# Output projection of an MLA layer: five tiles of B powers in the heads, weight tiles rounded ahead of the tables, x scaled by ScalarE

## The chip, the cores and the metric

The kernel runs on one core of a Trainium2 chip. The metric is device time in microseconds of one execution, the median over several runs. TensorE (PE) multiplies; VectorE (DVE), ScalarE (ACT) and GpSimd (POOL) work elementwise; SyncE (SP) issues most transfers. ScalarE and GpSimd issue transfers too, each on a queue of its own. All five engines run their own instruction streams in order and wait on semaphores.

## The reference

Two blocks run one after the other on 512 tokens of width 1024. The first is a gated MLP beside an RWKV-7 scan; the second has two layers, an MLA attention layer (16 heads, 512 latent and 256 context tokens) and an S5 state-space layer. The change lies at the seam of the two layers:

```python
v = jnp.einsum('bnhc,chv->bnhv', o_lat, w_uv).reshape(b, n, MLA_WIDTH)
return (v * jax.nn.silu(gate)) @ w_out          # the output projection of MLA
...
x = _layernorm(DEEPNORM_ALPHA * x + gt[:, None] * y_lat, ln_g[i], ln_b[i])   # alpha = sqrt(2) here
...
lam_bar = jnp.exp(lam_dt)                       # S5: powers of lam_bar times B and C, and
powers = jnp.exp(lam_dt[None] * jnp.arange(1, S5_CHUNK + 1, ...))   # tables of cosines and sines
```

## The kernel before

The kernel is one program with the order of each engine's work written out by hand. Its stages here are the 16 attention heads (about 640 to 1091 us), the output projection (to about 1229 us), the layer norm `ln2` (to about 1270 us) and the S5 layer. Work that S5 needs later is spread over engines that have room in the stages before it.

*Projection, TensorE.* `mla_out_steps_pe` makes eight output rows of 128 channels by 768 tokens. Each row m takes two weight tiles, 2m and 2m+1, of 128x1024. Weights and values are each split into a rounded part and a rest, so that a step of 128 channels is six matmuls of 384 columns, and a tile 48. Row 0 is begun inside the last head. Row m needs its tiles (`mla_out_w`, "rest") and the PSUM that row m-2 left (`residual2`, m-2).

*Weight tiles.* SP loads tile i into a ring of six slots when TensorE has freed one; a tile uses two slots, so three tiles fit. ScalarE rounds it (`mla_out_w_act`, L2946), VectorE subtracts the rounded part (`mla_out_w_dve`, L2954).

*Tables, ScalarE.* `table_act` makes sixteen tables: it loads angles from memory (384 KB, L2273), makes absolute values, sines and cosines (L2283, L2285, L2287) and stores the table (768 KB, L2289), both transfers on ScalarE's own queue. There are two buffers: the angles of m+1 go where table m-1 was, so their load waits for store m-1. In `mla_out_act` the rounding of tile i+2 and the tables alternate.

*Powers, VectorE.* A tile of B powers is six steps over 128x1024 (L2400). GpSimd stores it (1 MB) and loads the `b_bar` of the tile after next (128 KB). Four tiles are made in the heads (`b_pow_early_dve`, four steps in each head from head 9), eleven beside the projection (`b_pow_beside_dve`); the sixteenth comes later. In the heads VectorE's order is written out by pairs of score units: softmax maxima, normalisations (L2738, L2740), the gated product (L2849) that waits for `up_values` of TensorE (L2638), and steps of powers between them.

*Residual, VectorE.* In `mla_out_dve`, x and the context (h2) are multiplied by `ALPHA_2` (L3024) and each finished row is added with its gate (L3009); GpSimd sums the rows for `ln2` (L389).

*End of the stage.* SP waits for all tables to be stored (L4060), then loads the first `b_bar` and the first two halves of `c_pow` (L3977, L3983). TensorE's lag matmuls of S5 (L3258), ahead of the sums of `ln2` (L383), wait for these and for row 6's residual.

Of the kernel before, what the change touches and what calls it, by code (L numbers as in the profile page):

```python
# [14 lines left out]
ALU = mybir.AluOpType  # L15
ACT = mybir.ActivationFunctionType
# [50 lines left out]
CTX_AHEAD = 3  # L67
LATE_C_POW = 10
LATE_HEAD = 3
EARLY_B_POW = 4  # L70
B_POW_HEAD = 9
B_POW_A_HEAD = 4

MASKS = ["ident", "ones", "block_ones", "dup"]
CHUNK_MASKS = ["diag2_lower", "diag2_upper", "incl_upper", "strict_upper",
# [108 lines left out]
def build(nc, io, known):  # L184
# [6 lines left out]
    with memory:  # L191
# [2078 lines left out]
        def angle_load_act(act, m):  # L2270
            if m >= 2:
                act.wait_ge(table_stored[m % 2], 16 * (m // 2))
            act.dma_start(table_made[:, m % 2, N_TABLE // 2:N_TABLE], io["angle"][m]).then_inc(angle_loaded[m % 2], 16)  # L2273

        def table_act(act, m):

            if m == 0:
                angle_load_act(act, 0)
            if m + 1 < KE:
                angle_load_act(act, m + 1)  # L2280
            cosine, sine = table_made[:, m % 2, 0:N_TABLE // 2], table_made[:, m % 2, N_TABLE // 2:N_TABLE]
            act.wait_ge(angle_loaded[m % 2], 16 * (m // 2 + 1))
            nc.scalar.activation(cosine, sine, ACT.Abs).then_inc(act_done, 1)  # L2283
            act.wait_ge(act_done, act_count.up())
            nc.scalar.activation(sine, sine, ACT.Sin, scale=6.283185).then_inc(act_done, 1)  # L2285
            act_count.up()
            nc.scalar.activation(cosine, cosine, ACT.Sin, bias=eps[:, 4:5], scale=-6.283185).then_inc(act_done, 1)  # L2287
            act.wait_ge(act_done, act_count.up("s5", "table", m))
            act.dma_start(io["table"][m], table_made[:, m % 2, :]).then_inc(table_stored[m % 2], 16)  # L2289

        def tables_pool(pool):
            pool.wait_ge(*at("s5", "parameters"))
# [110 lines left out]
        def b_pow_early_dve(dve, a, b):  # L2403

            for n in range(a, b):
                if 0 <= n < STEPS_B_POW * EARLY_B_POW:
                    b_pow_dve(dve, n // STEPS_B_POW, n % STEPS_B_POW, b_pow_made, b_bar_read, pool_tmp)
# [426 lines left out]
        def head_dve(dve, h):  # L2834
# [37 lines left out]
            for pair in range(3):  # L2872
                if pair == 2 and h > 0:
                    gated(h - 1)
                softmax_dve(dve, n + 2 * pair)
                softmax_dve(dve, n + 2 * pair + 1)
                normalize_dve(dve, n + 2 * pair)
                if pair == 2 and h + 1 < HEADS:
                    q_abs_low_of(h + 1)
                if pair == 1 and late_here:  # L2880
                    c_pow_steps_dve(dve, late + 1, late + 3)
                if pair == 1 and h == HEADS - 1:
                    for k in range(1, 5):
                        gate2_low_dve(dve, k)
                if pair == 2 and h == HEADS - 1:
                    gate2_low_dve(dve, 5)
                if pair == 1:
                    b_pow_early_dve(dve, early + 1, early + 2)
                normalize_dve(dve, n + 2 * pair + 1)
                if pair == 0 and late_here:  # L2890
                    c_pow_steps_dve(dve, late, late + 1)
                if pair == 0:
                    b_pow_early_dve(dve, early, early + 1)
                if pair == 2:
                    b_pow_early_dve(dve, early + 2, early + 4)
                if pair == 0 and h >= HEADS - 2:
                    mla_out_w_dve(dve, h - (HEADS - 2))
                if pair == 0 and h == HEADS - 1:
                    gate2_low_dve(dve, 0)
                if pair == 2 and h == HEADS - 1:  # L2900
                    for k in range(6, 10):
                        gate2_low_dve(dve, k)
# [11 lines left out]
        def gate2_high_act(act, k):  # L2914

            act.wait_ge(*at("gated", k))
            if k == 0:
                act.wait_ge(*at("kr_copied"))
            if k == 1:
                act.wait_ge(*at("s5", "c_pow", KE - 1))  # L2920
            if k == 3:
                act.wait_ge(*at("q_pos", HEADS - 1))
            if k == 4:
                act.wait_ge(*at("scores", UNITS * (HEADS - 1) - 1))
            if k == 7:
                act.wait_ge(c_late_stored, 16 * (KE - LATE_C_POW))
            if k == 10:
                act.wait_ge(*at("scores", UNITS * HEADS - 1))
            if k == 14:
                act.wait_ge(*at("up_values", HEADS - 1))  # L2930
                act.wait_ge(*at("turned", UNITS * HEADS - 1))
            nc.scalar.activation(rounded(gate2_high[k]), gate2[:, k, :], ACT.Copy).then_inc(act_done, 1)
            act_count.up("gate2", "high", k)
# [50 lines left out]
        def mla_out_pe(pe):  # L2984
            mla_out_steps_pe(pe, 0, 14, KE)
            for m in range(1, KD):
                mla_out_steps_pe(pe, m, 0, KE)

        def mla_out_act(act):
            gate2_high_act(act, KE - 1)  # L2990
            made = 0
            for i in range(2 * KD):
                mla_out_w_act(act, i + 2)
                while made < min(KE, i + 2):
                    table_act(act, made)
                    made += 1

        B_POW_BESIDE = KE - 1 - EARLY_B_POW
        B_POW_A_SLOT = -(-STEPS_B_POW * B_POW_BESIDE // (2 * KD - 1))
# [1 line left out]
        def mla_out_dve(dve):  # L3001
            v = nc.vector
            for k in range(KE - 2, KE):
                gate2_low_dve(dve, k)
            h3_gain_dve(dve)
            def residual(m):
                dve.wait_ge(*at("mla_out", m))
                for i, (a, b) in enumerate(((0, CTX), (CTX, TC))):
                    v.scalar_tensor_tensor(out=h2[:, m, a:b], in0=mla_out_part(m, a, b), scalar=mods[0][:, 2 * KD + m, i:i + 1],  # L3009
                                           in1=h2[:, m, a:b], op0=ALU.mult, op1=ALU.add).then_inc(dve_done, 1)  # L3010
                    dve.wait_ge(dve_done, dve_count.up("residual2", m))
                dve_count.mark("ln2", "z", m)

            for m in range(KD):
                first = 2 * m * B_POW_A_SLOT
                mla_out_w_dve(dve, 2 * m + 2)
                b_pow_beside_dve(dve, first, first + 2)
                if m > 0:
                    residual(m - 1)
                b_pow_beside_dve(dve, first + 2, first + B_POW_A_SLOT)  # L3020
                mla_out_w_dve(dve, 2 * m + 3)
                if m == 0:
                    dve.wait_ge(x_back, 2 * 16)
                v.tensor_scalar(h2[:, m, :], h2[:, m, :], ALPHA_2, None, ALU.mult).then_inc(dve_done, 1)  # L3024
                dve.wait_ge(dve_done, dve_count.up())
                b_pow_beside_dve(dve, first + B_POW_A_SLOT, first + 2 * B_POW_A_SLOT)
            residual(KD - 1)

        sq2 = gate2[:, 0:KD, :]
# [1317 lines left out]
```

## Time and profile before

| | us |
|---|---|
| median of 3 runs (2104.47 to 2109.67) | 2104.88 |
| profiled execution, its time | 2106.93 |
| profiled execution, span | 2105.2 |
| TensorE busy | 1979.7 (94%) |
| VectorE busy | 1520.4 (72%) |
| ScalarE busy | 909.1 (43%) |
| GpSimd busy | 521.8 (25%) |

The busy time of an engine is a sum over stages with different limits. What an edit in one stage is worth is read from the chain of waits there: followed back from the last instruction, it names what each step waited for last. Rows name an engine, the line of the kernel and the tiles (out<-in). An engine's name with a q is its sequencer or the queue of its transfers.

### The profile page before, as it was taken

The numbers are of one execution on the slowest core, as the hardware profiler recorded it, in microseconds if no ns is written. First come the engines' busy times: TensorE is split into PE (matmuls) and PEld (weight loads), VectorE is DVE, ScalarE is ACT, GpSimd is POOL, SyncE is SP. The second block draws the span as 40 slices with busy tenths as digits, with TensorE's granted clock in tenths as the row PEclk, the third lists the DMA queues.
The fourth block names the chain that finished last, engine by engine and source line by source line (L and its number), as shares of the span: only waits on it lengthen the run. The fifth ranks groups of instructions, "written<-read, shape, count | busy, mean of one in ns | idle before, by whom it ended". The sixth has DMA issues, their size and how long they took to land.

```text
span 2105.2 us, 42824 instructions
## 1 busy us (share of the span) xinstructions
PE 1979.7 (94%) x17574; PEld 1616.2 (77%) x17574; DVE 1520.4 (72%) x2111; ACT 909.1 (43%) x1532; POOL 521.8 (25%) x419
## 2 busy tenths in 40 slices
PE   7999898899999999999998979999999899999996
PEld 6787787787886566555578957888877799999885
DVE  3366665368994688788868966888893798898844
ACT  3335543334324444444454456555443543443423
POOL 2553221140015999300001221111121111111000
PEclk9999999899999999999999989999999999999998
DMA  9221333332452122111138866999975423333321
GB/s 367 81 96 65 123 144 142 126 131 85 160 190 86 69 87 91 66 63 56 73 134 302 315 230 171 306 308 310 326 232 180 135 96 111 101 101 111 141 90 40
DMA packets 127506, 317.89 MB, mean 151 GB/s; under 512 B 12128, under 2 KB 59104, under 8 KB 120912
## 3 DMA queue, kind: packets, MB, share of 16 engines
q1 hardware_dynamic: 112032, 243.14, 34.3%
q0 software_dynamic: 10672, 53.14, 7.0%
q10 hardware_dynamic: 4608, 18.88, 2.4%
q8 instruction: 140, 2.29, 0.4%
q14 instruction: 54, 0.44, 0.1%
HBM read 238.69 MB, written 76.41 MB: 150 GB/s over the span
## 4 chain that ended last, share of the span: by engine, by line
PE 76%; DVE 9%; DMA 5%; ACT 5%; issue 4%; POOL 1%; SPq 0%; ACTq 0%; DVEq 0%; POOLq 0%
PE psum L523 15%; PE psum L3761 13%; PE psum L2016 7%; PE psum L3185 6%; PE psum L2631 5%; DMA made_table<-table_made 4%; PE psum L2594 3%; PE psum L1195 3%; PE psum L2606 3%; PE psum L3355 2%; PE psum L336 2%; PE psum L3305 2%; PE psum L3414 2%; PE psum L2682 1%; PE psum L2620 1%
## 5 line engine op out<-in xcount | busy, mean ns | idle before, releaser
L3185 PE MATMUL psum<-h,u_w 128*128 128x256 f32 (+1 forms) x768 | 157.8, 351 | 7.1 <-DVE h L3115 5.1
L523 PE MATMUL psum<-h_split,in_w 128*128 128x512 f32 x600 | 139.0, 391 | 1.5 <-POOL in_w L512 1.5
L3185 PEld LDWEIGHTS psum<-h,u_w 128*128 128x128 f32 x768 | 119.1, 192 | 26.4 <-issue 11.5
L3718 POOL TENSOR_TENSOR ring<-ring 128x1024 f32<-128x1024 f32 x16 | 54.2, 3386 | 318.7 <-DVE xT L3712 318.7
L523 PEld LDWEIGHTS psum<-h_split,in_w 128*128 128x128 f32 x600 | 111.9, 188 | 27.2 <-ACT prev L859 2.1
L512 POOL TENSOR_TENSOR u_w<-ring,u_w 128x512 fp32r<-128x512 f32 x42 | 54.2, 1291 | 272.8 <-ACT u_w L500 236.7
L505 DVE TENSOR_TENSOR w_split<-ring,w_split 128x512 fp32r<-128x512 f32 x54 | 40.7, 755 | 84.4 <-ACT w_split L500 84.2
L2016 PE MATMUL psum<-x_high,ring_split 128*128 128x512 f32 x272 | 101.1, 393 | 0.0
L2631 PE MATMUL psum<-area,ckv_tm 128*128 128x512 f32 (+1 forms) x256 | 100.4, 545 | 0.0
L2729 DVE TENSOR_REDUCE early<-psum 128x1 f32<-128x768 f32 (+1 forms) x96 | 74.8, 780 | 31.8 <-PE psum L2606 29.1
L512 POOL TENSOR_TENSOR in_w<-ring,in_w 128x512 fp32r<-128x512 f32 x50 | 78.0, 1560 | 79.1 <-ACT in_w L500 76.9
L523 PE MATMUL psum<-split,w_split 128*128 128x512 f32 x384 | 89.4, 396 | 4.5 <-DVE w_split L505 4.5
L3761 PE MATMUL psum<-split,w_split 128*128 128x256 f32 x688 | 89.4, 283 | 1.3 <-ACT w_split L3732 1.3
L523 PEld LDWEIGHTS psum<-split,w_split 128*128 128x128 f32 x384 | 73.5, 192 | 20.2 <-DVE w_split L505 4.7
L2763 ACT ACTIVATE area<-psum 128x768 f32<-128x768 f32 x64 | 52.0, 812 | 82.9 <-PE psum L2620 81.9
L2631 PEld LDWEIGHTS psum<-area,ckv_tm 128*128 128x128 f32 x256 | 47.4, 190 | 51.3 <-issue 48.9
L3761 PEld LDWEIGHTS psum<-split,w_split 128*128 128x128 f32 x688 | 85.4, 191 | 1.5 <-ACT w_split L3732 1.5
L3761 PE MATMUL psum<-split,x_high 128*128 128x256 f32 x592 | 77.4, 284 | 2.5 <-DVE x_high L3740 2.5
L2016 PE MATMUL psum<-ctx_high,ring_split 128*128 128x256 f32 x272 | 78.3, 288 | 0.0
L500 ACT ACTIVATE w_split<-ring 128x512 fp32r<-128x512 f32 x54 | 34.1, 632 | 101.6 <-PE psum L523 99.0
L3761 PEld LDWEIGHTS psum<-split,x_high 128*128 128x128 f32 x592 | 72.8, 188 | 3.8 <-DVE x_high L3740 2.9
L2016 PE MATMUL psum<-h_low,ring_split 128*128 128x256 f32 (+1 forms) x272 | 70.1, 340 | 0.0
(527 smaller groups left out, 5271.4 us busy)
## 6 DMA issues: line engine op xcount, KB each, us to landing
ring<-in_s_glu SPq DMA_DIRECT2D x64, 512.0 KB, 3.3
ring<-in_w_mod SPq DMA_DIRECT2D x48, 512.0 KB, 5.3
c_pow<-made_c_pow SPq DMA_DIRECT2D x32, 576.0 KB, 5.1
ring<-in_s_in SPq DMA_DIRECT2D x32, 512.0 KB, 6.8
b_pow<-made_b_pow SPq DMA_DIRECT2D x15, 1024.0 KB, 10.4
ring<-in_w_in SPq DMA_DIRECT2D x25, 512.0 KB, 3.3
made_table<-table_made ACTq DMA_DIRECT2D x16, 768.0 KB, 4.7
table<-made_table SPq DMA_DIRECT2D x32, 384.0 KB, 6.4
```

The lines of the kernel that those rows point to most:

```text
L512: nc.gpsimd.tensor_tensor(rounded(buffer(u, 1)), source(u), buffer(u, 0), ALU.subtract).then_inc(pool_done, 1)
L523: ins = nc.tensor.matmul(out, rounded(buffer(u, w)[:, ks]), values(x, k), start=(first and k == 0 and n == 0), stop=(last and k == UNIT_K ...
L1195: ins = nc.tensor.matmul(psum[half(odd), b, a + tt * CHUNK:a + (tt + 1) * CHUNK], lhs(half(odd), tt), rhs(half(odd), tt), start=True, stop ...
L2016: ins = nc.tensor.matmul(o, weights, h2_part(x, k, a, n), start=(k == 0 and w == 0 and x == 0), stop=(k == KD - 1 and w == 1))
L2594: mm(o, q_abs_of(h, u, q_part), rounded(ckv_parts[c_part][:, a:a + m]), start=(q_part == 0 and c_part == 0), stop=False)
L2606: last[u] = mm(o, r, kr[rows_of(u), a:a + m], start=False, stop=True)
L2631: ins = mm(o, ckv_tm[:, k, :], pt[:, k, :], start=(k == 0), stop=(k == kt - 1))
L2729: v.tensor_reduce(sm[:, n % 3, 0:1], scores_of(n), AX.X, ALU.max).then_inc(dve_done, 1)
L2763: nc.scalar.activation(dst, psum[:, 6:8, 0:3 * P].rearrange("p b (k c) -> p b k c", k=3), ACT.Copy).then_inc(act_done, 1)
L3185: ins = nc.tensor.matmul(o, rounded(u_w[:, u % 4, w, kk * P:(kk + 1) * P]), h3_part(x, k)[:, a:a + size], start=(k == 0 and n == 0), stop= ...
L3718: nc.gpsimd.tensor_tensor(left_plain(i, "S3"), left_plain(i, "A11"), left_plain(i, "S3"), ALU.subtract).then_inc(pool_done, 1)
L3761: ins = nc.tensor.matmul(product_of(i, q), left[:, k * P:(k + 1) * P], rounded(rounded_chunks[:, low_n if x else high_n, k, :]), start=(w ...
```

## The change

Five tiles of powers are made in the heads, with five steps in each of heads 9 to 14 in place of four (the added step is in pair 1), and ten beside the projection. The scaling by `ALPHA_2` moves from VectorE to ScalarE (`h2_scaled_act`). The angle load of table m+1 moves from ahead of table m to behind its store, and the first two angle loads to the start of the projection, ahead of tile 2 and of the last `gate2_high`. ScalarE's loop takes the tiles 3 to 15 in turn, each followed by a scaling (the first eight) and one or two tables. VectorE's loop has four power steps between two tiles in place of five, and the residual behind the first tile of a row.

```diff
-EARLY_B_POW = 4
+EARLY_B_POW = 5
 B_POW_HEAD = 9
-B_POW_A_HEAD = 4
+B_POW_A_HEAD = 5
...
         def table_act(act, m):
-            if m == 0:
-                angle_load_act(act, 0)
-            if m + 1 < KE:
-                angle_load_act(act, m + 1)
...
             act.dma_start(io["table"][m], table_made[:, m % 2, :]).then_inc(table_stored[m % 2], 16)
+            if 1 <= m < KE - 1:
+                angle_load_act(act, m + 1)
...
                 if pair == 1:
-                    b_pow_early_dve(dve, early + 1, early + 2)
+                    b_pow_early_dve(dve, early + 1, early + 3)
                 normalize_dve(dve, n + 2 * pair + 1)
...
                 if pair == 2:
-                    b_pow_early_dve(dve, early + 2, early + 4)
+                    b_pow_early_dve(dve, early + 3, early + 5)
...
+        def h2_scaled_act(act, m):
+            if m == 0:
+                act.wait_ge(x_back, 2 * 16)
+            nc.scalar.activation(h2[:, m, :], h2[:, m, :], ACT.Copy, scale=ALPHA_2).then_inc(act_done, 1)
+            act_count.up("h2_scaled", m)
+
         def mla_out_act(act):
+            for m in range(2):
+                angle_load_act(act, m)
+            mla_out_w_act(act, 2)
             gate2_high_act(act, KE - 1)
             made = 0
-            for i in range(2 * KD):
-                mla_out_w_act(act, i + 2)
-                while made < min(KE, i + 2):
-                    table_act(act, made)
-                    made += 1
+            for i in range(3, 2 * KD):
+                mla_out_w_act(act, i)
+                if i - 3 < KD:
+                    h2_scaled_act(act, i - 3)
+                for m in range(made, i - 2 + (i - 1) // 4):
+                    table_act(act, m)
+                    made = m + 1
...
             def residual(m):
                 dve.wait_ge(*at("mla_out", m))
+                dve.wait_ge(*at("h2_scaled", m))
...
             for m in range(KD):
                 first = 2 * m * B_POW_A_SLOT
-                mla_out_w_dve(dve, 2 * m + 2)
-                b_pow_beside_dve(dve, first, first + 2)
-                if m > 0:
+                if m == 0:
+                    mla_out_w_dve(dve, 2)
+                else:
+                    b_pow_beside_dve(dve, first - B_POW_A_SLOT, first)
+                    mla_out_w_dve(dve, 2 * m + 2)
                     residual(m - 1)
-                b_pow_beside_dve(dve, first + 2, first + B_POW_A_SLOT)
+                b_pow_beside_dve(dve, first, first + B_POW_A_SLOT)
                 mla_out_w_dve(dve, 2 * m + 3)
-                if m == 0:
-                    dve.wait_ge(x_back, 2 * 16)
-                v.tensor_scalar(h2[:, m, :], h2[:, m, :], ALPHA_2, None, ALU.mult).then_inc(dve_done, 1)
-                dve.wait_ge(dve_done, dve_count.up())
-                b_pow_beside_dve(dve, first + B_POW_A_SLOT, first + 2 * B_POW_A_SLOT)
             residual(KD - 1)
```

## Rows read from the trace of the kernel before

**Rows 1.** Page, part 1: busy us (share of the span) xinstructions.
```profile
PE 1979.7 (94%) x17574; PEld 1616.2 (77%) x17574; DVE 1520.4 (72%) x2111; ACT 909.1 (43%) x1532; POOL 521.8 (25%) x419
```

**Rows 2.** Chain of waits, 1060 to 1290 us: start us, us, what.
```profile
1077.31 3.15 PE psum L2974 x18
...
1098.12 3.25 DMA made_table<-table_made
...
1104.34 5.79 DMA made_table<-table_made
...
1110.53 0.85 ACT table_made L2283
...
1113.11 4.48 DMA made_table<-table_made
...
1179.39 6.44 DMA made_table<-table_made
...
1215.14 3.59 DMA made_table<-table_made
...
1220.55 8.75 DMA c_pow<-made_c_pow
...
1229.34 1.20 PE psum L3258 x63
```

**Rows 3.** Chain of waits, 1104 to 1202 us: share of that stretch by line.
```profile
by line: DMA made_table<-table_made 65.7%; ACT table_made L2287 10.2%; ACT table_made L2283 9.6%; ACT table_made L2285 9.5%; ACTq L2273 4.0%; issue 1.6%
```

**Rows 4.** ScalarE's groups, 1091 to 1229 us: busy us, mean ns, idle before, releaser.
```profile
L2946 ACT ACTIVATE ring_split<-ring 128x1024 fp32r<-128x1024 f32 x14 | 14.8, 1061 | 7.3 <-ACT table_made L2287 4.1 <-DMA ring<-in_mla_out 2.3 <-PE psum L2974 0.9
...
L2283 ACT ACTIVATE table_made<-table_made 128x768 f32<-128x768 f32 x16 | 13.6, 848 | 59.1 <-DMA made_table<-table_made 56.7 <-DMA table_made<-made_angle 2.4
```

**Rows 5.** TensorE's waits, 1085 to 1275 us: us in total, times, longest us.
```profile
PE psum L2974 <- DVE early L3009: 8.8, 5, 3.9
...
PE psum L2974 <- DVE ring_split L2954: 3.2, 1, 3.2
```

**Rows 6.** VectorE's groups, 1091 to 1229 us, columns as in rows 4.
```profile
L2400 DVE TENSOR_TENSOR area<-area,power 128x1024 f32<-128x1024 f32 x22 | 30.0, 1364 | 1.0 <-DMA area<-made_b_bar 0.3
...
L2400 DVE TENSOR_TENSOR dve_tmp<-area,power 128x1024 f32<-128x1024 f32 x22 | 28.5, 1294 | 0.7
L2954 DVE TENSOR_TENSOR ring_split<-ring,ring_split 128x1024 fp32r<-128x1024 f32 x14 | 17.2, 1226 | 8.5 <-ACT ring_split L2946 8.1
L3009 DVE SCALAR_TENSOR_TENSOR early<-psum,misc,early 128x256 f32<-128x256 f32 (+1 forms) x15 | 9.1, 609 | 7.7 <-PE psum L2974 7.2
L3024 DVE TENSOR_SCALAR early<-early 128x768 f32<-128x768 f32 x8 | 4.4, 554 | 0.0
```

**Rows 7.** VectorE in order of time, heads 11 and 14: start, us, idle before.
```profile
952.14 1.23 DVE L2400 TENSOR_TENSOR early<-early,power 128x1024 f32<-128x1024 f32 x1
...
956.65 0.96 DVE L2849 TENSOR_TENSOR gate<-psum,gate 128x768 f32<-128x768 f32 x1 [1.86 <-PE psum L2638]
...
1038.11 0.96 DVE L2849 TENSOR_TENSOR gate<-psum,gate 128x768 f32<-128x768 f32 x1 [1.46 <-PE psum L2638]
```

**Rows 8.** ScalarE's transfer issued at 1176.15: xcount, KB, us to landing.
```profile
table_made<-made_angle ACTq DMA_DIRECT2D x1, 384.0 KB, 7.8
```

**Rows 9.** SP's transfers issued at 767.99, 768.46, 1219.12, 1229.1.
```profile
made_c_pow<-xT SPq DMA_DIRECT2D x1, 1152.0 KB, 6.0
...
q_pos<-in_bc SPq DMA_DIRECT2D x1, 128.0 KB, 5.9
...
const<-made_b_bar SPq DMA_DIRECT2D x1, 128.0 KB, 2.2
...
c_pow<-made_c_pow SPq DMA_DIRECT2D x1, 576.0 KB, 5.1
```

**Rows 10.** Busy us (x) by stretch, then PEclk, DMA share, GB/s.
```profile
1110.00:1219.00 109.00, 100.21 (x557) 98.73 (x556) 102.38 (x90) 48.07 (x54) 22.91 (x23) 0.98 0.84 309
...
1119.80:1123.00 3.20, 3.20 (x10) 3.20 (x11) 3.13 (x3) 1.79 (x2) 0.00 (x0) 0.52 0.97 394
```

## Prediction

> **What bounds the kernel now.** I read the page first. TensorE is busy for 94% of the span [rows 1], so a change beside it pays only where TensorE waits or where something else sets the end of a stage. The edit lies in the output projection of the MLA layer (about 1091 to 1229 us) and in heads 9 to 14 ahead of it. I therefore took the chain of waits for that stretch, then TensorE's waits, then the other engines' groups.
>
> The chain does not run through TensorE there. From 1098 us to 1219 us it is one loop that turns sixteen times: a table store lands, ScalarE issues the next angle load, makes one table (three activations), stores it, and waits for that store [rows 2]. Between 1104 and 1202 us the table stores alone are 65.7% of the chain: 64.4 us for twelve stores, 5.37 us each [rows 3]. The cause is the order in `table_act`: the load of angles m+1 goes into the buffer of table m-1, so ScalarE waits for store m-1 ahead of the activations of table m. ScalarE stands idle 56.7 us for these stores [rows 4]. One turn is 5.37 + 0.40 (the issue, 1110.13 to 1110.53) + 2.58 (the activations, to 1113.11) = 8.35 us.
>
> TensorE runs almost level with this loop. Its stage has two kinds of wait, 8.8 us for the residual on VectorE (L3009) and 3.2 us for a weight tile (L2954), 12.0 us in all [rows 5]. Its own work is 48 matmuls for each weight tile: 18 took 3.15 us [rows 2], so a tile takes 8.4 us and an output row of two tiles 16.8 us. VectorE needs, per output row, ten power steps of 1.29 to 1.36 us (I use 1.32), two tiles of 1.23, a residual in two parts (9.1 us in eight rows, 1.1) and a scaling of 0.55 [rows 6]: 17.3 us, more than TensorE. That is why TensorE waits once per row. Two ends meet at 1229 us: TensorE's last row, and the c_pow loads, which SP issues only when all tables are stored. They land at 1229.3 (1220.55 + 8.75), and the lag matmuls start at 1229.34 [rows 2].
>
> **The change, part by part.** *The fifth tile of powers in the heads.* Six heads get one more step of 1.23 us, in pair 1 ahead of the second normalisation. Behind it on VectorE stands L2849, which sits idle for `up_values`: 1.86 us in the head shown, 1.46 us in the tightest of the six [rows 7]. The step fits, and I cost it at 0. Without that cover it is 6 x 1.23 = 7.4 us. One store and one b_bar load go along to POOL's queue in the heads, where nothing else waits on it. In the projection GpSimd's fifth sum for `ln2` falls behind its last power store, with the sixth; both are made while the c_pow loads below are on their way, so 0 again.
>
> *VectorE in the projection.* Per row, eight steps in place of ten and no scaling: 10.6 + 2.5 + 1.1 = 14.2 us, under TensorE's 16.8. VectorE is no longer late, and the 12.0 us of TensorE's waits could go. That is all that can be won here, since the tiles themselves take what they take; less about 1 us, because the angle loads and the rounding of tile 2 now stand ahead of the last `gate2_high` (0.85 and 1.06 us of ScalarE).
>
> *The scaling on ScalarE.* Eight activations over 128x768; the nearest row of that shape is L2283, 0.85 us [rows 4]. They stand between a tile's rounding (1.06 us) and a table. Together that is 1.9 us of ScalarE per table, where it waited 5.37 us for a store: hidden as long as ScalarE goes on waiting for transfers.
>
> *The order of tiles and tables.* Tile 3 had two tables ahead of it and now has none; tile 9 had eight and has seven; but thirteen slots must hold sixteen tables, so the last tile has fifteen ahead of it, where it had fourteen. If the loop of the tables is slow, the last tile comes with it.
>
> *The angle load moved behind the store.* This decides. Load m+1 is now issued some 0.3 us after store m, on the same queue of ScalarE. The wait ahead of it, for store m-1, is over by then. The next table waits for the load, and the load has 768 KB in front of it. So the loop becomes: store m issued, load m+1 lands after L, 2.64 us of activations, store m+1 issued. A turn is L + 2.64, where it was 8.35.
>
> What is L? The trace has no angle load behind a store, so I bound it.
> - The two kinds do queue behind one another. The angle load issued at 1176.15 landed after 7.8 us, at 1183.95 [rows 8]; the store issued behind it at 1179.39 landed at 1185.83 [rows 2], 1.9 us after the load. So 768 KB pass in 1.9 us once the queue is theirs, and 384 KB in about 0.95.
> - In the heads a 128 KB load issued 0.47 us behind a 1152 KB store took 5.9 us, and the store 6.0; a load of that size with no store ahead took 2.2 [rows 9]. The load lands about 0.4 us after the store, not beside it.
> - Low end: the quietest store, 3.25 us [rows 2], and 0.95 behind it: L = 4.2.
> - High end: the store's time above its quiet latency stretched for half as many bytes again: 3.25 - 1.9 = 1.35 fixed, (5.37 - 1.35) x 1.5 + 1.35 = 7.4.
> - I take the mean store and the load behind it, 5.37 + 0.95 = 6.3. It is nearer the upper end because the transfer engines are busy for 0.84 of this stretch [rows 10] and little of that traffic goes away: one power store of eleven.
>
> The Trainium skill's page DMA: Bandwidth & Descriptors (Anatomy of one DMA) fits a transfer (issued from GpSimd) as 2.0 us and its bytes at 436 GB/s. For a store and a load in one go, 1.18 MB, that is an estimate of 4.7 us, and L = 4.7 would make the change some 10 us faster. For a store alone it gives 3.8 us; the quiet one undercuts that, and the mean of 5.37 exceeds it by 1.6.
>
> **The sum.** Table 1 is stored at about 1105 us, as before (1104.34 [rows 2]): ScalarE has tiles 2 to 4, two scalings and table 0 ahead of it, and tile 4 has first to be loaded. With a turn of 6.3 + 2.64 = 8.94, table 15 follows fourteen turns later, at 1230.2. Its store has nothing behind it and takes 3.6 us, like the last one of before: 1233.8. SP's issues up to the second c_pow load take 1.8 (1215.14 + 3.59 to 1220.55): 1235.6. The load took 8.75 us beside a power store, and one like it 5.1 without [rows 2, 9]; VectorE's last powers are due about 1237, behind it, so I take 6: 1241.6. The lag matmuls started at 1229.34, so the stage ends 12.3 us later. TensorE's own last row ends ahead of that: tile 15 is rounded behind table 14 (1221.3), subtracted by 1223.8 and multiplied by 1232.2. In the wait TensorE stands idle for some 9 us; after its longest wait of this stage, 3.9 us, its granted clock was 0.52 [rows 5, 10], the lower level of 1.2 GHz in place of 2.4, so the 4 us of matmuls that follow may take 1 to 3 us longer, which I leave to the range.
>
> The profiled execution has a span of 2105.2 and a time of 2106.93; with 12.3 it becomes 2119.2. The median is 2104.88, 2.05 below the profiled one, so I forecast 2104.9 + 12.3 = **2117 us**.
>
> **The rivals.** The stage breaks even where 1105 + 14 x turn + 3.6 + 1.8 + 6 = 1229.3: a turn of 8.06, L = 5.4. A difference of 0.3% (6.3 us), about what a measurement of this kernel can tell from no change, is 0.45 us of L.
> - *The load slips in behind the store almost free* (L up to 4.95). Then TensorE sets the pace again and the 12.0 us of waits go, less 1. For it: the quiet store with its load is 4.2 us, and the queue rests while the activations run. Against: ten power stores and a dozen tile loads run in the same stretch, and even a store with nothing of its own behind it took 5.37 us in the mean there. At L = 4.9 a turn is 7.54, table 15 comes at 1210.6 and the stage ends 7 us earlier: 2098. At the floor, with TensorE as the bound, 2094. Chance 0.20. The Trainium skill's fit, above, speaks for this case.
> - *One wait for another, level* (L 4.95 to 5.85): 2099 to 2111, about 2105. For it: the loop moves the same bytes as before, and loses 0.40 us of issue. Chance 0.18.
> - *The heads grow too*: the extra step is not covered in all heads, up to 7.4 us more on the forecast, 2124. Against: the idle 1.46 to 1.86 us ahead of L2849 in every one of the six. Chance 0.07.
> - The forecast, L from 5.85 to 7.4: chance 0.55. Its own range is 2111 to 2133.
>
> So: faster 0.20, same 0.18, slower 0.62. The range for 8 in 10 runs from 2095, near the floor of the faster case, to 2129; it leaves out the lowest of the faster case and the highest L.
>
> **What would show it.** Right: ScalarE's idle time ahead of L2283 is put down to the angle loads and no more to the table stores; those loads land 6 us or more after the store ahead of them is issued; table stores are 9 us apart; L3009 is gone from TensorE's waits, and weight tiles (L2954), from tile 10 on, take its place; heads 9 to 14 keep their length; the c_pow load lands after 1238. Wrong: angle loads that land within 5 us of the store ahead, stores 7.5 us apart, and a last row that ends near 1214. A longer head, or L2849 without idle time, would show the fourth case.

## The result, and the profile after

The change makes the kernel slower: 2124.92 us (median of 4 runs, 2121.02 to 2130.0) against 2104.68 (2103.8 to 2109.67). The ratio is 1.0084, 95% interval 1.0051 to 1.0117. By the medians the change costs 20.2 us, by the ratio 17.7. The profiled execution took 2127.49 us, its span is 2125.8, 20.6 more than before. The profiled executions of two later kernels, tables_first (a span of 4882 us) and swap_five_sums (3250 us), ran in a slow state, count in no ratio, and give no stage below, so both kernels were run a second time.

The page, part 1, of the changed kernel: busy us, share of the span, instructions. TensorE's busy time grew by 1.7 us [rows 1], so the time lies in waits.

```profile
PE 1981.4 (93%) x17574; PEld 1617.3 (76%) x17574; DVE 1506.6 (71%) x2103; ACT 913.9 (43%) x1540; POOL 515.6 (24%) x419
```

The chain of waits of the changed kernel from 1085 to 1262 us: start us, us, what. The place of the table stores [rows 2] is taken by angle loads, thirteen of them, with tables 3 to 15 behind them.

```profile
1102.51 5.90 DMA ring<-in_mla_out
...
1113.06 9.64 DMA table_made<-made_angle
...
1125.68 4.62 DMA table_made<-made_angle
...
1217.05 4.58 DMA table_made<-made_angle
...
1231.95 6.81 DMA made_table<-table_made
...
1240.58 8.38 DMA c_pow<-made_c_pow
...
1249.01 1.96 PE psum L3265 x64
1250.97 3.90 PE psum L383 x8
```

Each of these loads is issued some 0.36 us after the store ahead of it. The thirteen take 4.58 to 9.64 us from issue, 6.2 in the mean, so L is 6.56. From the store of table 2 (1112.70) to that of table 15 (1231.95) a turn takes 119.25 / 13 = 9.17 us; before it was (1215.14 - 1113.11) / 13 = 7.85.

The last of these thirteen turns was a short one before, 3.49 us: table 15 has no further angle load ahead of it, so it waits for its own angles and not for the store of table 14, as the chain of before shows.

```profile
1204.81 3.87 DMA made_table<-table_made
1208.70 3.84 DMA table_made<-made_angle
```

Over the first twelve turns the kernel before has (1211.65 - 1113.11) / 12 = 8.21 us, near the 8.35 of the prediction, and the changed kernel 9.29. So the change lengthens a turn by 1.1 us, and by 1.3 if the short last turn is counted. Behind the last store the chain is that of before, with longer members: 6.81 us for the store (3.59 before), 8.38 for the load (8.75), and the lag matmuls start at 1249.01 in place of 1229.34. None of the scalings stands in the chain over the thirteen turns.

ScalarE's groups in the changed kernel, 1087 to 1240 us, columns as in rows 4: the table stores are gone from the idle time, the angle loads stand there, and the rounding of tiles has come to wait for transfers too.

```profile
L2944 ACT ACTIVATE ring_split<-ring 128x1024 fp32r<-128x1024 f32 x14 | 14.8, 1058 | 19.7 <-DMA ring<-in_mla_out 7.7 <-ACT table_made L2283 6.6 <-issue 3.5
...
L2279 ACT ACTIVATE table_made<-table_made 128x768 f32<-128x768 f32 x16 | 13.5, 842 | 60.8 <-DMA table_made<-made_angle 60.8
```

The waits of the changed kernel, 1085 to 1275 us: us in total, times, longest. VectorE waits 42.1 us for rounded tiles, where it was 8.1 [rows 6]; TensorE's wait for the residual has grown from 8.8 us [rows 5] to 20.9; and it waits 8.5 us for c_pow at the end.

```profile
DVE ring_split L2952 <- ACT ring_split L2944: 42.1, 8, 14.0
...
PE psum L2972 <- DVE early L3019: 20.9, 4, 9.6
...
PE psum L3265 <- DMA c_pow<-made_c_pow: 8.5, 1, 8.5
```

The heads kept their length. VectorE in order of time in the changed kernel, the gated product of heads 11 and 14: start, us, idle before. The idle time of 1.86 and 1.46 us [rows 7] has shrunk to 1.26 and 0.20, and has not gone. Both products start 2.6 us earlier than in the trace of before. That lead is not the change's: it is there in head 8 (873.11 us in place of 875.71), ahead of the first added step.

```profile
954.09 0.96 DVE L2847 TENSOR_TENSOR gate<-psum,gate 128x768 f32<-128x768 f32 x1 [1.26 <-PE psum L2636]
...
1035.54 0.96 DVE L2847 TENSOR_TENSOR gate<-psum,gate 128x768 f32<-128x768 f32 x1 [0.20 <-PE psum L2636]
```

The windows of the changed kernel, columns as in rows 10. Over the thirteen turns the transfer engines are busy for 0.70, where the stretch before showed 0.84 [rows 10]; the last matmuls run at a granted clock of 0.65.

```profile
1112.70:1231.95 119.25, 98.03 (x519) 96.53 (x519) 75.44 (x65) 46.98 (x54) 15.47 (x19) 0.90 0.70 246
...
1249.00:1255.00 6.00, 5.84 (x72) 3.59 (x72) 0.44 (x3) 1.92 (x4) 0.00 (x0) 0.65 1.05 417
```

### The profile page after: what moved, and what is told of

The parts are those of the page before. It is cut to its first block, busy times and chain, and to the rows that moved or that the text cites. A ratio compares the mean times of both kernels' runs of the same rounds, so it can differ in the third digit from the quotient of the medians.

```text
span 2125.8 us, 42823 instructions
## 1 busy us (share of the span) xinstructions
PE 1981.4 (93%) x17574; PEld 1617.3 (76%) x17574; DVE 1506.6 (71%) x2103; ACT 913.9 (43%) x1540; POOL 515.6 (24%) x419
## 4 chain that ended last, share of the span: by engine, by line
PE 74%; DVE 9%; DMA 6%; ACT 5%; issue 4%; POOL 1%; SPq 1%; ACTq 0%; DVEq 0%; POOLq 0%
PE psum L523 15%; PE psum L3768 13%; PE psum L2016 7%; PE psum L3192 6%; PE psum L2629 5%; DMA table_made<-made_angle 4%; PE psum L2592 3%; PE psum L1195 3%; PE psum L2604 2%; PE psum L3362 2%; PE psum L336 2%; PE psum L3421 1%; PE psum L3312 1%; PE psum L2680 1%; PE psum L612 1%
## 5 line engine op out<-in xcount | busy, mean ns | idle before, releaser
L3192 PEld LDWEIGHTS psum<-h,u_w 128*128 128x128 f32 x768 | 118.8, 191 | 27.4 <-issue 12.3
L2972 PE MATMUL psum<-high_mid,ring_split 128*128 128x384 f32 x224 | 56.3, 351 | 22.0 <-DVE early L3019 20.9
```

What stands on the lines that cost most here:

```text
L2972: ins = nc.tensor.matmul(mla_out_part(m, a, a + HALF), weights, rounded(values), start=(k == 0 and w == 0 and x == 0), stop=(k == KE - 1 a ...
L3192: ins = nc.tensor.matmul(o, rounded(u_w[:, u % 4, w, kk * P:(kk + 1) * P]), h3_part(x, k)[:, a:a + size], start=(k == 0 and n == 0), stop= ...
```

## The experiments

Two theories were set against each other at first. *Queue theory*: the loss comes from the angle load that stands behind a store on ScalarE's queue. *Order theory*: it comes from the new order on ScalarE, where a tile that waits for its ring slot stands ahead of tables. The table sums up all kernels. Ratios are to the kernel before, on the same chip. The other columns come from one profiled execution each, in us. The stage runs from the last but one `gate2_high` (1090.05 before, 1087.46 changed) to the first centring step of `ln2` on VectorE; "table 2" and "table 15" are when their stores are issued, counted from the start of the stage; a turn is the difference over thirteen.

| kernel | ratio (95%) | stage | table 2 | turn | table 15 |
|---|---|---|---|---|---|
| before | 1 | 143.4 | 23.1 | 7.85 | 125.1 |
| changed | 1.0084 (1.0051 to 1.0117) | 167.5 | 25.2 | 9.17 | 144.5 |
| only_load_behind | 1.0048 (1.0019 to 1.0078) | 153.2 | 18.5 | 9.05 | 136.2 |
| tables_first | 1.0062 (1.0043 to 1.0081) | | | | |
| tables_first_again | 1.0043 (1.0018 to 1.0068) | 156.5 | 18.5 | 9.24 | 138.7 |
| residual_ahead | 1.0083 (1.0054 to 1.0113) | 165.3 | 25.0 | 8.96 | 141.5 |
| small_power_stores | 1.0026 (1.0003 to 1.0050) | 152.8 | 24.4 | 8.38 | 133.4 |
| load_at_old_place | 1.0024 (1.0002 to 1.0046) | 148.2 | 25.7 | 7.83 | 127.5 |
| load_before_store | 0.9999 (0.9970 to 1.0029) | 142.1 | 26.6 | 7.54 | 124.7 |
| swap_tables_first | 0.9972 (0.9951 to 0.9992) | 144.2 | 19.4 | 8.15 | 125.3 |
| swap_alone | 0.9964 (0.9941 to 0.9987) | 143.8 | 17.9 | 8.22 | 124.8 |
| five_in_heads | 0.9988 (0.9968 to 1.0009) | 142.2 | 22.9 | 7.58 | 121.5 |
| swap_five_sums | 0.9961 (0.9942 to 0.9979) | | | | |
| swap_five_sums_again | 0.9959 (0.9939 to 0.9979) | 139.8 | 17.7 | 7.84 | 119.7 |

The stage of one execution and the ratio disagree by up to 8 us (swap_alone), so a few us in that column decide nothing. The traced executions were not all typical: load_before_store took 2100.11 us where its median is 2108.76, five_in_heads 2097.01 (2105.58), swap_alone 2114.46 (2103.27), residual_ahead 2133.3 (2120.62). The turns are means over thirteen. The short last turn is in those of before, load_at_old_place and five_in_heads, which have 8.21, 8.16 and 7.92 over the first twelve; the four kernels with the load ahead of the store have 7.69 to 8.32, and the four with it behind the store and all power stores 9.06 to 9.29.

**load_before_store.** The changed kernel, with each angle load issued just ahead of the store.

```diff
+            if 1 <= m < KE - 1:
+                angle_load_act(act, m + 1)
             act.dma_start(io["table"][m], table_made[:, m % 2, :]).then_inc(table_stored[m % 2], 16)
-            if 1 <= m < KE - 1:
-                angle_load_act(act, m + 1)
```

> The changed kernel with two lines exchanged: angle load m+1 is issued just ahead of store m, no longer just behind it. Queue theory (the load waits for the 768 KB store ahead of it on ScalarE's queue, and this alone makes the loss): the load lands 3 to 5 us after its issue, a turn of the tables falls from 9.3 us to 6.5 to 7.5, table 15 is stored by about 1205 to 1215, TensorE sets the end of the stage and the waits of before are gone: 2092 to 2100 us, 5 to 12 below the kernel before. Rival (order theory: weight tiles stand behind up to fifteen tables on ScalarE, and the residual behind the tile on VectorE): the order of that work is untouched, so the time stays above 2112.

Measured: 2108.76 us, ratio 0.9999. The whole loss goes with the exchange of two neighbouring issues, 0.36 us apart, and the turn falls from 9.17 to 7.54 us. Order theory as the main cause falls; but the gain that queue theory expected is not there either. The chain of waits of this kernel, end of the stage, shows what took it:

```profile
1195.57 0.84 ACT table_made L2281
...
1198.18 1.06 ACT ring_split L2944
...
1199.34 0.06 DVE ring_split L2952
...
1218.08 1.24 DVE area L2398
...
1220.16 1.84 POOL early L389
...
1222.07 1.82 POOL early L389
...
1223.93 2.86 PE psum L383 x8
```

A tile was rounded behind a late table; VectorE's power steps and residuals queued behind it in order, and its last step (1218.08) held GpSimd's last power store, with the sums of rows 5 and 6 behind that. So `ln2` waited for the sums. The forecast put them at 0, which holds in the changed kernel, where the c_pow loads land later, and not here.

**load_at_old_place.** The changed kernel, with load m+1 back ahead of the activations of table m.

```diff
         def table_act(act, m):
+            if 1 <= m < KE - 1:
+                angle_load_act(act, m + 1)
...
-            if 1 <= m < KE - 1:
-                angle_load_act(act, m + 1)
```

> The changed kernel with the angle load m+1 back ahead of the activations of table m, behind the wait for store m-1, as in the kernel before; everything else of the change stays. Queue theory: the turn goes back to about 8.3 us, table 15 is stored near 1219 and the c_pow loads land near 1229: 2101 to 2109 us, level with the kernel before, the gain on VectorE hidden behind the tables. Order theory: the tiles still stand behind the tables and the scaling is still on ScalarE, so 2112 or more.

Measured: 2109.18 us, ratio 1.0024: the turn is 7.83, that of before, and 0.6% of the 0.84 is gone, at the upper end of what queue theory expected. What remains, 0.24% with an interval that just leaves out 1, is the cost of the rest of the change in this order.

**only_load_behind.** The kernel before, with only the load moved behind the store (and loads 0 and 1 ahead of table 0).

```diff
-            if m + 1 < KE:
-                angle_load_act(act, m + 1)
+                angle_load_act(act, 1)
...
             act.dma_start(io["table"][m], table_made[:, m % 2, :]).then_inc(table_stored[m % 2], 16)
+            if 1 <= m < KE - 1:
+                angle_load_act(act, m + 1)
```

> The kernel before with one part of the change alone: angle load m+1 is issued behind store m. Powers, scaling and order of the tiles are those of before. Queue theory: a turn of 9 to 9.5 us, table 15 stored near 1234 to 1240, 2120 to 2128 us, as slow as the changed kernel. Order theory: without the new order of tiles and the scaling on ScalarE it stays within 6 us of the kernel before, below 2111.

Measured: 2112.25 us, ratio 1.0048, between the times that the two theories expected. The turn is what queue theory says (9.05 us; fourteen loads of 4.55 to 8.85, 5.98 in the mean), but the loop starts 6.7 us earlier in the stage than in the changed kernel. So the move of the loads alone, the first two included, makes somewhat more than half the loss.

**residual_ahead.** The changed kernel, with the residual ahead of the row's first tile on VectorE.

```diff
-                    mla_out_w_dve(dve, 2 * m + 2)
                     residual(m - 1)
+                    mla_out_w_dve(dve, 2 * m + 2)
```

> The changed kernel with the residual of row m-1 ahead of tile 2m+2 on VectorE, where it stood behind it; the profile of the changed kernel puts 20.9 us of TensorE's waits down to that residual. Queue theory: these waits follow from the late tiles and the stage ends with the tables, so nothing is won: 2119 to 2129 us, and the waits go to the tiles. Order theory: about half of the 20.9 us comes back, 2110 to 2116.

Measured: 2120.62 us, ratio 1.0083, nothing won, as queue theory has it. Its waits, 1085 to 1275 us, columns as above: TensorE's wait for the residual is gone, and the wait for the tile stands in its place, 19.1 us where it was 20.9.

```profile
DVE ring_split L2952 <- ACT ring_split L2944: 38.3, 9, 12.3
...
PE psum L2972 <- DVE ring_split L2952: 19.1, 6, 8.3
```

So L3019 in the changed kernel only passes on what the tiles lack.

**tables_first, tables_first_again.** The changed kernel with ScalarE's order of before; the load stays behind the store.

```diff
-            for i in range(3, 2 * KD):
+            for i in range(3, 2 * KD + 2):
+                while made < min(KE, i - 1):
+                    table_act(act, made)
+                    made += 1
                 mla_out_w_act(act, i)
                 if i - 3 < KD:
                     h2_scaled_act(act, i - 3)
-                for m in range(made, i - 2 + (i - 1) // 4):
-                    table_act(act, m)
-                    made = m + 1
```

> The changed kernel with one thing put back: on ScalarE tables 0 and 1 stand ahead of tile 3 and each later table ahead of the next tile, as before; the angle load stays behind the store of the table ahead. Only_load_behind cost 10 us, the whole change some 20. Order theory (the rest is lost because a tile that waits for its ring slot stands ahead of the tables): the loss falls to that of only_load_behind or less, a time 8 to 14 us below the changed kernel, and the store of table 2 comes some 6 us earlier in the stage. Queue theory alone (the whole loss is the load behind the store, and the loop is as long whatever stands between the tables): within 4 us of the changed kernel.

> Tables_first once more, for its stage (the execution profiled there was disturbed). It was 0.6% above the kernel before; load_behind alone was 0.5%. Order theory: table 2 is stored some 6 us earlier in the stage than in the changed kernel, TensorE waits less than the changed kernel's 20.9 us for residuals, and the fourteen turns after table 1 take 9.0 to 9.3 us each, so that the c_pow loads are 3 to 8 us earlier. Rival: the tables' turn is longer than 9.3 us and eats what the earlier start gave.

Measured: 2121.98 and 2117.83 us, ratios 1.0062 and 1.0043, so 0.2 to 0.4% (5 to 9 us) under the changed kernel, less than the 8 to 14 expected, and the intervals overlap with that of the changed kernel. The trace is the firmer evidence. The turn is unchanged (9.24); table 2 is stored 6.7 us earlier, table 15 5.8, and TensorE waits 7.0 us for residuals in place of 20.9. So a part of the loss belongs to the order; its size is not settled. What the order costs shows at the start. ScalarE in the changed kernel: start, us, and in brackets the idle time before. Tile 5 stands ahead of table 2 and waits 7.25 us for a load that is issued only when TensorE has freed tile 2 (1102.51).

```profile
1101.21 0.33 ACTq L2285 DMA_DIRECT2D made_table<-table_made  x1
...
1108.43 1.06 ACT L2944 ACTIVATE ring_split<-ring 128x1024 fp32r<-128x1024 f32 x1 [7.25 <-DMA ring<-in_mla_out]
...
1112.70 0.33 ACTq L2285 DMA_DIRECT2D made_table<-table_made  x1
```

ScalarE in tables_first_again, the same view: tables 0 to 2 are done before tile 4, and nothing waits for a ring slot; the 1.85 us are the wait for store 0 ahead of the next angle load.

```profile
1097.89 0.33 ACTq L2285 DMA_DIRECT2D made_table<-table_made  x1
...
1099.71 1.06 ACT L2944 ACTIVATE ring_split<-ring 128x1024 fp32r<-128x1024 f32 x1 [1.85 <-DMA made_table<-table_made]
...
1105.41 0.33 ACTq L2285 DMA_DIRECT2D made_table<-table_made  x1
```

**swap_tables_first.** The edit of tables_first and that of load_before_store in one kernel.

```diff
+                while made < min(KE, i - 1):
+                    table_act(act, made)
+                    made += 1
                 mla_out_w_act(act, i)
...
+            if 1 <= m < KE - 1:
+                angle_load_act(act, m + 1)
             act.dma_start(io["table"][m], table_made[:, m % 2, :]).then_inc(table_stored[m % 2], 16)
```

> The same order of tiles and tables, and each angle load just ahead of the store of the table ahead of it. Load_before_store, which has the swap and the new order, was level with the kernel before. Order theory: with both mechanisms undone the lighter VectorE pays, TensorE waits under 5 us in the stage, and the time is 4 to 12 us under the kernel before. Rival (VectorE's steps bound the stage in load_before_store, whatever ScalarE does): level with the kernel before, within 4 us, and VectorE's wait for rounded tiles goes down without any gain.

Measured: 2103.19 us, ratio 0.9972, 5.9 us under the kernel before by the ratio, as order theory has it, and 0.27% under load_before_store, with overlapping intervals. The traces of these two don't show that the order pays here: table 2 is stored 7.2 us earlier in the stage, and table 15 at 125.3 against 124.7. TensorE no longer waits for a residual, and 1.5 us in all for tiles. Its waits, 1085 to 1275 us, columns as above, have one long member in the stage:

```profile
PE psum L3265 <- DMA c_pow<-made_c_pow: 11.6, 1, 11.6
```

The last row is done and the tables are not (table 15 at 125.3, as before), so what the lighter VectorE gives is lost in front of the c_pow loads.

**swap_alone.** The kernel before, with loads 0 and 1 ahead of table 0 and load m+1 between the activations and the store of table m.

```diff
-            if m + 1 < KE:
-                angle_load_act(act, m + 1)
+                angle_load_act(act, 1)
...
+            if 1 <= m < KE - 1:
+                angle_load_act(act, m + 1)
             act.dma_start(io["table"][m], table_made[:, m % 2, :]).then_inc(table_stored[m % 2], 16)
```

> The kernel before with only the swap: loads 0 and 1 ahead of table 0, load m+1 between the activations and the store of table m. Nothing else is changed, VectorE has its ten steps a row. Queue theory: a turn of the loop is a load of 3.5 to 5.5 us and 2.6 of activations, 6.5 to 8 us in place of 8.35, so all tables are stored some 5 to 20 us before the last row ends; TensorE and VectorE, level with the tables before, then set the end: 1 to 4 us faster, no more. If the loop was not the end of the stage at all: no difference. If the store of a table is slower behind its load: slower by 3 us or more.

Measured: 2103.27 us, ratio 0.9964, 6 us under the shared median of before and 7.6 by the ratio, more than expected. The turn is 8.22, no shorter than before, although nothing waits for a store ahead of it. Its profiled stage is as long as that of before (143.8), and the traced execution took 11 us more than the median, so the trace doesn't show where they are won: this stays open.

**five_in_heads.** The kernel before with only the fifth tile of powers in the heads (the two constants and the step in pair 1).

```diff
-EARLY_B_POW = 4
+EARLY_B_POW = 5
...
-B_POW_A_HEAD = 4
+B_POW_A_HEAD = 5
...
-                    b_pow_early_dve(dve, early + 1, early + 2)
+                    b_pow_early_dve(dve, early + 1, early + 3)
...
-                    b_pow_early_dve(dve, early + 2, early + 4)
+                    b_pow_early_dve(dve, early + 3, early + 5)
```

> The kernel before with only the fifth tile of powers moved into heads 9 to 14 (a fifth step in pair 1) and so ten tiles beside the projection. The forecast costed the step in the heads at 0 and its absence in the projection at nothing while the tables set the end: within 2 us of the kernel before, L3010's waits of TensorE smaller than 8.8 us. If the step is not covered in the heads: up to 7 us slower. If VectorE was the end of the stage: 3 to 8 us faster.

Measured: 2105.58 us, ratio 0.9988, an interval that holds 1. TensorE's waits for the residual fall from 8.8 to 1.9 us, as expected, and 4.6 us of wait for c_pow stand at the end of the stage in their place. This part is not what costs.

**small_power_stores.** The changed kernel, each power store beside the projection cut to a sixteenth. It leaves out most of those stores, and S5 reads the powers of the first five tiles in their place.

```diff
-                pool.dma_start(io["b_pow"][m], b_pow_out[m % 2]).then_inc(b_pow_stored[m % 2], 16)
+                pool.dma_start(io["b_pow"][m][:, 0:128], b_pow_out[m % 2][:, 0:128]).then_inc(b_pow_stored[m % 2], 16)
...
-io["b_pow"][m]).then_inc(b_pow_ready[m % 2], 16)
+io["b_pow"][m % EARLY_B_POW if m < KE - 1 else m]).then_inc(b_pow_ready[m % 2], 16)
```

> The changed kernel with the ten stores of powers beside the projection cut from 1024 to 64 KB each; S5 then reads the powers of the first five tiles in their place, so the output is another. Contention theory (an angle load lands 6.6 us after the store ahead of it because power stores and weight tiles share the transfer engines; alone it takes some 4.95): the mean falls to 4.7 to 5.6 us, a turn to 7.7 to 8.6, and the time to 2101 to 2114. Latency theory (a load behind a store of that size takes its 6 us and more whatever else runs): a turn stays at 9.0 or more and the time within 5 us of the changed kernel.

Measured: 2112.6 us, ratio 1.0026, as contention theory has it. The turn falls to 8.38, so L = 8.38 - 2.64 = 5.7, just above the 4.7 to 5.6 expected, where it was 9.17 - 2.64 = 6.5. The window over its thirteen turns, columns as in rows 10:

```profile
1116.31:1225.31 109.00, 95.61 (x522) 95.01 (x521) 76.79 (x66) 47.02 (x54) 15.60 (x19) 0.94 0.62 207
```

The transfer engines are at 0.62, and the turn is still longer than the 7.85 of before with all its stores (8.44 and 8.21 over the first twelve). So the power stores' traffic makes 0.8 us of the changed kernel's turn. The kernel before has that traffic too, and it was not run without it, so the 0.8 can't be set against what the change adds to a turn. Nor does the added time come from waiting for the load ahead of the activations as such: load_before_store does that as well, and has a turn of 7.54. It comes from the store that stands in front of the load.

**swap_five_sums, swap_five_sums_again.** A version meant to beat both: swap_alone, five_in_heads, and the sums of rows 5 and 6 ahead of GpSimd's wait for the last power tile.

```diff
             for m in range(EARLY_B_POW, KE - 1):
+                while m == KE - 2 and added < KD - 2:
+                    added += 1
+                    ln2.add_pool(pool, added)
                 pool.wait_ge(*at("s5", "b_pow", m))
```

> A version meant to beat both: the kernel before with swap_alone's order of load and store, the fifth tile of powers in the heads, and GpSimd's sums of rows 5 and 6 for the layer norm ahead of its wait for the last power tile. If the transfers set the tables' turn: one power store less in the loop (1 MB in some 33) takes 2 to 4 us off it, and the time is 6 to 10 us under the kernel before. If they don't, it stays level with swap_alone, 5 to 8 us under.

> Swap_five_sums once more, for its trace (the execution profiled there was disturbed) and a second set of times: it was 0.39% under the kernel before, interval 0.21 to 0.58. If the transfers set the tables' turn, the thirteen turns after table 2 take 7.3 to 7.8 us each where they took 7.85 before, and the stage from the last head's gate to the first step of the layer norm is 2 to 6 us shorter than the 143.4 us of before; if the gain is elsewhere, turn and stage are as before.

Measured: 2100.32 and 2100.86 us, ratios 0.9961 and 0.9959, by the ratios some 8 us under the kernel before and 26 (1.2%) under the changed one. It is not clear of swap_alone (0.9964). The turn is 7.84, as before, against what was expected (over the first twelve turns 7.94, where before has 8.21); the stage is 3.6 us shorter, and the loop starts earlier in it (table 2 at 17.7, 23.1 before). The window over its thirteen turns:

```profile
1106.54:1208.49 101.95, 100.10 (x561) 99.81 (x560) 95.66 (x81) 45.51 (x51) 18.77 (x22) 0.98 0.88 309
```

The transfer engines are at 0.88 and 309 GB/s, TensorE is busy for 100.10 of 101.95 us, and 5.4 us are left of its wait for c_pow.

## Why the prediction was right, and where it missed

**The mechanism held, the size fell short.** The forecast was 12.3 us slower, and the medians lie 20.2 apart. The load behind the store sets the turn. Three kernels with the load behind the store and all power stores, two of them with the old order of tiles, have turns of 9.05 to 9.24 us, and residual_ahead 8.96; all kernels without it have 7.54 to 8.22. ScalarE's wait is put down to the angle loads, as forecast. The forecast of a turn was 8.94. The exchange in load_before_store shows the cause: it leaves the order of all other work as it is and takes the whole loss away.

**The sum, term by term.** Up to the lag matmuls it came out 7.4 us short, and 10.0 counted from the start of the stage, which lies 2.6 us earlier in this trace:

| term | forecast | measured |
|---|---|---|
| table 1 stored | 1105 | 1101.2 |
| fourteen turns | 125.2 | 130.7 |
| last store | 3.6 | 6.8 |
| SP up to the second c_pow load | 1.8 | 1.8 |
| c_pow load | 6 | 8.4 |
| lag matmuls start | 1241.6 | 1249.0 |

- *L = 6.3.* The mean was 6.56, and both of its parts are near: those thirteen stores landed 5.40 us after their issue in the mean (5.37 in the forecast), the loads 1.17 behind them (0.95). Right in size, above all the reading that the upper end is nearer because the traffic stays. small_power_stores shows this part: with those stores cut to a sixteenth it is 5.7. The low end of 4.2 was too low: of all loads behind a store, in the changed kernel and in only_load_behind, none landed less than 4.55 us after its issue, 4.9 after its store's.
- *Table 1 as before.* Of the 3.8 us by which it came early, 2.6 are the lead of the trace. From the start of the stage it was stored at 13.8 us, where it was 14.3: near, and partly by luck. Loads 0 and 1 at the start of the projection let the loop start earlier, at 11.0 in only_load_behind, which the forecast didn't count; the tiles and scalings ahead of table 1 take 2.8 us of this back.
- *The first turn.* It took 11.5 us, where the forecast had 8.94 and tables_first_again has 7.5. The forecast named tile 4's load and overlooked tile 5's, which blocks ScalarE for 7.25 us ahead of table 2. This is the step that was missing. By the ratios of the changed kernel and tables_first, the order of tiles and tables is worth 0.2 to 0.4%, not clear of noise; by their traces, 5.8 us at table 15.
- *The tail.* The last store and the c_pow load met a power store, issued at 1230.83 and at 1239.44. The forecast had the last of these at 1237, behind a c_pow load issued at 1235.6; it went out 1.1 us ahead of that load. VectorE's powers were late as the tables were, since the same late tiles hold them up.
- *The clock.* TensorE stood idle 8.5 us ahead of the lag matmuls. From 1249.01 to 1250.97, while they ran, its granted clock was 0.50, the lower level of 1.2 GHz, where it had been 1.00, or 2.4 GHz, in the kernel before; the 0.65 of the window shown mixes the two levels. The lag matmuls took 1.96 us (1.20 before [rows 2]) and those of L383 3.90 (2.79 before), 1.9 together, within the 1 to 3 that the range allowed.

**TensorE's waits: the wrong label.** The forecast said that L3009 goes and the weight tiles (L2954) take its place. They are the cause, but the wait shows at L3019, since the residual now stands behind the late tile on VectorE; residual_ahead turns it into the forecast's label at the same time.

**The step in the heads at 0: right.** five_in_heads is within 0.3% of the kernel before and 0.20 us of idle time are left in the tightest head. The rival that the heads grow is out.

**The lighter VectorE and the 12 us.** The forecast counted them as lost when the tables set the end. swap_tables_first shows that they are lost even where the load costs nothing: TensorE waits for no residual there, and stands idle 11.6 us for c_pow instead. five_in_heads shows the same exchange of waits. Against swap_alone, which has the heavy VectorE, it wins nothing (0.9972 and 0.9964).

**The faster rival.** It needed L below 4.95. Single loads behind a store come to that (4.58 + 0.36 = 4.94 us), but no mean does, not even with the power stores cut. The Trainium skill's fit in DMA: Bandwidth & Descriptors (Anatomy of one DMA) gave an estimate of 4.7 for a store and a load in one go: the quiet turns come within 0.25 us of it, and the mean of 6.56 is 1.9 above. The transfer engines were busy for 0.70 here; with the power stores cut, at 0.62, L was 5.7.

## What to carry to other kernels

When a load that an engine waits for next moves behind a store on the same queue, add the store's time to the load's: here the load landed 6.56 us after the store's issue, and the turn grew by 1.1 to 1.3 us. Issue what is needed next first, as load_before_store does; two neighbouring issues exchanged were worth 0.8% of the changed kernel. And ahead of a loop that must not stop, look for every instruction that can wait on another engine's buffer, here a ring slot that TensorE frees.

## What the runs showed that was not expected

- A shorter chain hardly shortened the turn. With the load ahead of the store no table waits for the store ahead of it any more, and the turn still is 7.54 to 8.22 us (7.69 to 8.32 over the first twelve, where the kernel before has 8.21), with the transfer engines busy for 0.84 to 0.88 at 294 to 309 GB/s. The kernel before has 0.85 and 311 over its thirteen turns. This fits a loop held by its traffic; that the floor is the traffic was not tested in the swapped order.
- The kernel before loses about 5 us at the start of its loop: table 2 is stored 23.1 us into the stage, and 17.7 to 19.4 us with the first two loads ahead of table 0 and the old order of tiles.
